# Pool blocks of a fused transformer kernel: order of the last two chunks, place of the bank copies, and spread of the top-k and shifted-sum work

**Profiler page.** The page is one execution under the profiler, slowest core; times in us unless marked ns, Lnnn a source line. Parts: engine busy times, 40 slices in busy tenths (PEclk is TensorE's granted clock), DMA queues, the critical chain, the costliest instruction groups (busy, mean ns, idle before and its releaser), DMA issues.

```text
span 2343.6 us, 31624 instructions
## 1 busy us (share of the span) xinstructions
PE 2325.7 (99%) x11386; PEld 1946.5 (83%) x11386; DVE 1544.2 (66%) x1962; ACT 1129.6 (48%) x1404; POOL 47.5 (2%) x61
## 2 busy tenths in 40 slices
PE   9999999999999999999999999999999999999998
PEld 8788888888888888888888888888888888888886
DVE  6587576867777777668656666677556456456557
ACT  6444545644445555544454444455444434444443
POOL 1000000000000000000100000000000000000000
PEclk9999999999999999999999999999999999999999
DMA  9556546666666666665699659955755655665644
GB/s 310 148 170 215 163 153 180 189 190 191 192 190 189 189 189 194 188 192 182 215 176 188 179 172 171 180 186 187 215 172 175 195 169 172 198 186 162 197 154 144
DMA packets 220322, 433.87 MB, mean 185 GB/s; under 512 B 13392, under 2 KB 13680, under 8 KB 219456
## 3 DMA queue, kind: packets, MB, share of 16 engines
q1 hardware_dynamic: 218256, 422.50, 62.9%
q0 software_dynamic: 1536, 9.75, 1.2%
q10 hardware_dynamic: 432, 0.30, 0.0%
HBM read 430.30 MB, written 2.11 MB: 185 GB/s over the span
## 4 chain that ended last, share of the span: by engine, by line
PE 97%; DVE 2%; ACT 1%; DMA 0%; issue 0%; SPq 0%; DVEq 0%; ACTq 0%
PE acc L536 75%; PE mix L536 19%; DVE w_lo L1537 1%; PE mix L603 0%; PE mix L681 0%; DMA raw<-in_w_in 0%; PE mix L935 0%; PE mix L957 0%; PE mix L697 0%; ACT w_hi L1037 0%; PE mix L712 0%; DVE tmp L1876 0%; DVE res L1550 0%; DVE arena L1884 0%; DVE res L2310 0%
## 5 line engine op out<-in xcount | busy, mean ns | idle before, releaser
L1537 DVE TENSOR_TENSOR w_lo<-raw,w_hi 128x1024 fp32r<-128x1024 f32 x788 | 961.1, 1223 | 568.9 <-ACT w_hi L1037 564.0
L1037 ACT ACTIVATE w_hi<-raw 128x1024 fp32r<-128x1024 f32 (+1 forms) x793 | 836.5, 1057 | 839.2 <-PE acc L536 646.6
L536 PE MATMUL acc<-w_hi,x_both 128*128 128x512 f32 x3040 | 973.2, 395 | 0.3 <-DVE z L1837 0.3
L536 PEld LDWEIGHTS acc<-w_hi,x_both 128*128 128x128 f32 x3040 | 570.8, 188 | 119.4 <-issue 1.4
L536 PE MATMUL acc<-w_lo,x_both 128*128 128x512 f32 x1520 | 591.7, 389 | 0.0
L536 PEld LDWEIGHTS acc<-w_lo,x_both 128*128 128x128 f32 x1520 | 285.8, 188 | 58.3 <-issue 1.4
L536 PE MATMUL acc<-x_both,w_hi 128*128 128x512 f32 (+2 forms) x960 | 322.5, 387 | 2.9 <-DVE z L1837 2.9
L536 PE MATMUL mix<-x_both,w_hi 128*128 128x512 f32 x768 | 267.0, 394 | 0.0
L536 PE MATMUL acc<-w_hi,y_hi 128*128 128x512 f32 x640 | 253.6, 396 | 2.3 <-DVE y_lo L1701 2.1
L536 PE MATMUL acc<-x_both,w_lo 128*128 128x256 f32 x912 | 250.8, 280 | 0.4 <-DVE w_lo L1537 0.4
L536 PE MATMUL acc<-w_hi,y_lo 128*128 128x512 f32 x640 | 249.4, 390 | 0.0
(11 more groups left out here) (220 smaller groups left out, 1469.4 us busy)
## 6 DMA issues: line engine op xcount, KB each, us to landing
raw<-in_ret_w_in SPq DMA_DIRECT2D x192, 512.0 KB, 4.2
raw<-in_w_up SPq DMA_DIRECT2D x176, 512.0 KB, 4.2
raw<-in_fox_w_in SPq DMA_DIRECT2D x128, 512.0 KB, 5.5
raw<-in_w_down SPq DMA_DIRECT2D x88, 512.0 KB, 3.6
raw<-in_w_in SPq DMA_DIRECT2D x79, 512.0 KB, 3.6
raw<-in_ret_w_out SPq DMA_DIRECT2D x64, 512.0 KB, 3.9
raw<-in_w_out SPq DMA_DIRECT2D x32, 512.0 KB, 3.8
raw<-in_fox_w_out SPq DMA_DIRECT2D x32, 512.0 KB, 4.3
```

Of the source, the lines that this page charges most:

```text
L536: return nc.tensor.matmul(o, l, r, start=start, stop=stop)
L1037: return nc.scalar.activation(o, i_, f, **kw)
L1537: V.tensor_tensor(lo, raw[:, g.base % RAW, :], hi, ALU.subtract).then_inc(lo_done, 1)
```

**Timings so far.**

| | us |
|---|---|
| median of 3 runs | 2347.74 |
| lowest, highest | 2345.84, 2348.54 |
| profiled execution: time | 2345.88 |
| profiled execution: span | 2343.6 |
| granted TensorE clock | 0.999 |
| PE busy | 2325.7 (99%) |
| DVE busy | 1544.2 (66%) |
| ACT busy | 1129.6 (48%) |
| DMA, mean over the span | 185 GB/s |

**Reference program.**

```python
z = rmsnorm(x, g) @ w_in                      # pool 1024 | q | k | v 1024 each | q_idx 16x64 | k_idx 64 | w_idx 16
# pool mixer: moving means over 2, 4, 8 and 16 tokens, one window per 256 columns
mean = (csum[:, 1:] - csum[:, lo]) / cnt
d    = mean - u                               # then one 256x256 matmul per group, times pool_scale
# indexer: 16 heads of 64, causal scores, the 64 best keys of each query
rel    = relu(einsum('bthd,bsd->bths', q_idx, k_idx))
iscore = einsum('bths,bth->bts', rel, w_idx)
_, sel = top_k(where(causal, iscore, neg), 64)
# attention over the selected keys; then w_out, an FFN, and the second block (forgetting attention, retention)
```

**Patch.** In each pool block the last two chunks are taken by halves: first half of chunk 6, first half of chunk 7, second half of chunk 6, second half of chunk 7. The bank copies move into the slots: the first pair of banks is copied and summed in slot 6 after its heads, the second in slot 7 ahead of its heads. The two slot loops of eight become one of sixteen. A top-k round (find the 8 largest, replace them) is cut in two half rounds, one a slot, so that the top-k takes slots 0 to 15 and not 0 to 7, and its mask is made in slot 16. The shifted sums move from slots 8 to 12 to slots 1 to 12, one operation a slot, and the pool matmuls from slots 11 to 18 to slots 14 to 21.

```diff
--- before.py
+++ after.py
@@ -84,7 +84,7 @@
 
 
 INDEX_AT = {5: (0, 1), 6: (2, 3), 7: (4, 5), 8: (6,), 9: (7, 8), 10: (9, 10), 11: (11, 12), 12: (13, 14), 13: (15,)}
-POOL_AT = 11
+POOL_AT = 14
 FIRST_HALF = L1_BLOCKS % 2
 
 
@@ -737,16 +737,11 @@
 
             def columns_block(g, free, banks, step, slot=0, phase=None, halved=False):
 
-                halves = (FIRST_HALF, 1 - FIRST_HALF)
-                for c in range(CH):
+                def part(c, order):
+
+                    at = (g.base + c) % SPLIT
                     by_k = phase == 0 and c < 2
-                    if not by_k:
-                        if phase is not None:
-                            pe.wait_ge(xt_lo, 8 * phase + c + 1)
-                        pe.wait_ge(lo_done, g.at(c + 1))
-                    at = (g.base + c) % SPLIT
-                    order = [(k, half) for half in halves for k in range(KC)]
-                    for n, (k, half) in enumerate(sorted(order) if by_k else order):
+                    for n, (k, half) in enumerate(order):
                         if by_k and n == 0:
                             pe.wait_ge(first_lo, 2 * c + 2)
                         if by_k and n == 2:
@@ -767,8 +762,25 @@
                             done = mm(o, w_hi[:, at, cols_of], x_both[:, :, kt, :], kt == 0, kt == KT - 1)
                             if kt == 0:
                                 mm(o[:, 0, :], w_lo[:, at, cols_of], x_hi[:, kt, :], False, False)
-                        if halved and c == CH - 1 and n == 1:
-                            done.then_inc(half_done, 1)
+                    return done
+
+                halves = [[(k, half) for k in range(KC)] for half in (FIRST_HALF, 1 - FIRST_HALF)]
+                for c in range(CH):
+                    if not (phase == 0 and c < 2):
+                        if phase is not None:
+                            pe.wait_ge(xt_lo, 8 * phase + c + 1)
+                        if not (halved and c == CH - 1):
+                            pe.wait_ge(lo_done, g.at(c + 1))
+                    if halved and c == CH - 2:
+                        part(c, halves[0])
+                        pe.wait_ge(lo_done, g.at(c + 2))
+                        part(c + 1, halves[0]).then_inc(half_done, 1)
+                        done = part(c, halves[1])
+                    elif halved and c == CH - 1:
+                        done = part(c, halves[1])
+                    else:
+                        order = halves[0] + halves[1]
+                        done = part(c, sorted(order) if phase == 0 and c < 2 else order)
                     done.then_inc(used, 1)
                     if phase == 1 and c + 4 < 8:
                         xt(1, c + 4)
@@ -1214,12 +1226,11 @@
                     act.wait_ge(rbc_mm, 1)
                     a_(rbc, acc[1][0][:, 0:S], ACT.Copy).then_inc(rbc_sb, 1)
 
-            def pool_low(b):
-
-                for n, half in enumerate((FIRST_HALF, 1 - FIRST_HALF)):
-                    f = 2 * half
-                    copy_low(pool_in[:, 4 * b + f:4 * b + f + 2, 2:S + 2], acc_banks[:, f:f + 2, :],
-                             (used, 26 + 8 * b) if n else (half_done, b + 1), half_copied)
+            def pool_low(b, n):
+
+                f = 2 * (FIRST_HALF, 1 - FIRST_HALF)[n]
+                copy_low(pool_in[:, 4 * b + f:4 * b + f + 2, 2:S + 2], acc_banks[:, f:f + 2, :],
+                         (used, 26 + 8 * b) if n else (half_done, b + 1), half_copied)
 
             first_block(0, Count(0))
             act.wait_ge(g_full, 16)
@@ -1230,17 +1241,18 @@
             a_(kwT[0:NARROW, :], acc[0][0][0:NARROW, 0:S], ACT.Copy).then_inc(drained[0], 1)
 
             def indexer(s):
+                if s % CH == CH - 1:
+                    pool_low(s // CH, 1)
                 for h in INDEX_AT.get(s, ()):
                     act.wait_ge(rel_mm, h + 1)
                     if h >= 2:
                         act.wait_ge(rel_add, h - 1)
                     a_(rel[:, h % 2, :], M[h % 2][:, 0:3 * P], ACT.Relu, scale=float(IDX_HEADS * IDX_DIM) ** -0.5)\
                         .then_inc(rel_sb, 1)
-
-            slots(Count(18), 8, indexer)
-            pool_low(0)
-            slots(Count(26), 8, indexer, 8)
-            pool_low(1)
+                if s % CH == CH - 2:
+                    pool_low(s // CH, 0)
+
+            slots(Count(18), 16, indexer)
 
             def pool_step(s):
                 t = s - POOL_AT
@@ -1818,6 +1830,8 @@
                         done = V.tensor_scalar(w_idx[:, t, :], M[2][:, t * IDX_HEADS:(t + 1) * IDX_HEADS], rs[:, t:t + 1],
                                                rs[:, t:t + 1], ALU.mult, ALU.mult)
                     link(done)
+                if s % CH == CH - 1:
+                    pool_sum(s // CH, 1)
                 for h in INDEX_AT.get(s, ()):
                     v.wait_ge(rel_sb, h + 1)
                     if h > 0:
@@ -1827,22 +1841,21 @@
                         done = V.scalar_tensor_tensor(isc[:, c], rel[:, h % 2, c], w_idx[:, t, h:h + 1], isc[:, c],
                                                       ALU.mult, ALU.add)
                     done.then_inc(rel_add, 1)
-
-            def pool_sum(b):
-
-                for n, half in enumerate((FIRST_HALF, 1 - FIRST_HALF)):
-                    f = 2 * half
-                    v.wait_ge(half_copied, 2 * b + n + 1)
-                    u = pool_in[:, 4 * b + f:4 * b + f + 2, 2:S + 2]
-                    V.tensor_tensor(u, acc_banks[:, f:f + 2, 0:S], u, ALU.add)\
-                        .then_inc(drained[(3 + b) % 2] if n else half_out, 1)
-                v.wait_ge(half_out, b + 1)
-                block_out(v, Count(3 + b))
-
-            slots(Count(18), 8, indexer)
-            pool_sum(0)
-            slots(Count(26), 8, indexer, 8)
-            pool_sum(1)
+                if s % CH == CH - 2:
+                    pool_sum(s // CH, 0)
+
+            def pool_sum(b, n):
+
+                f = 2 * (FIRST_HALF, 1 - FIRST_HALF)[n]
+                v.wait_ge(half_copied, 2 * b + n + 1)
+                u = pool_in[:, 4 * b + f:4 * b + f + 2, 2:S + 2]
+                V.tensor_tensor(u, acc_banks[:, f:f + 2, 0:S], u, ALU.add)\
+                    .then_inc(drained[(3 + b) % 2] if n else half_out, 1)
+                if n:
+                    v.wait_ge(half_out, b + 1)
+                    block_out(v, Count(3 + b))
+
+            slots(Count(18), 16, indexer)
 
             def topk(s):
 
@@ -1850,16 +1863,17 @@
                     v.wait_ge(rel_add, 16)
                     v.wait_ge(c_full, 16 * 5)
                     link(V.tensor_tensor(isc, isc, causal[:], ALU.add))
-                if s < 8:
+                if s < 16 and s % 2 == 0:
                     for t in range(TOK):
                         c = slice(t * P, (1 + 2 * t) * P)
                         done = V.max(top8[:, t, :], isc[:, c])
                     link(done)
+                elif s < 16:
                     for t in range(TOK):
                         c = slice(t * P, (1 + 2 * t) * P)
                         done = V.match_replace(isc[:, c], top8[:, t, :], isc[:, c], TAKEN)
                     link(done)
-                if s == 8:
+                if s == 16:
                     link(V.tensor_scalar(pen[:], isc, TAKEN * 0.9, NEG, ALU.is_gt, ALU.mult))
                     link(V.tensor_tensor(pen[:], pen[:], causal[:], ALU.min))
 
@@ -1889,20 +1903,29 @@
 
             def windows(s):
 
-                if s in (8, 10):
-                    b = (s - 8) // 2
-                    scaled(b)
-                    doubled(sum_odd, 8, pool_in[:, 4 * b:4 * b + 4, :], 2, 1)
+                if s == 1:
+                    scaled(0)
+                elif s == 2:
+                    doubled(sum_odd, 8, pool_in[:, 0:4, :], 2, 1)
+                elif s == 3:
+                    doubled(sum_even, 4, sum_odd, 8, 2, 2)
+                elif s == 4:
+                    less_mean(0, sum_odd, 8)
+                elif s == 5:
+                    less_mean(1, sum_even, 4)
+                elif s == 6:
+                    scaled(1)
+                elif s == 7:
+                    doubled(sum_odd, 8, pool_in[:, 4:8, :], 2, 1)
+                elif s == 8:
+                    doubled(sum_even, 4, sum_odd, 8, 2)
                 elif s == 9:
-                    doubled(sum_even, 4, sum_odd, 8, 2, 2)
-                    less_mean(0, sum_odd, 8)
-                    less_mean(1, sum_even, 4)
+                    doubled(sum_odd, 8, sum_even, 4, 4)
+                elif s == 10:
+                    doubled(sum_even, 4, sum_odd, 8, 8, 2)
                 elif s == 11:
-                    doubled(sum_even, 4, sum_odd, 8, 2)
-                    doubled(sum_odd, 8, sum_even, 4, 4)
+                    less_mean(2, sum_odd, 8)
                 elif s == 12:
-                    doubled(sum_even, 4, sum_odd, 8, 8, 2)
-                    less_mean(2, sum_odd, 8)
```

**Predicted.** The prediction took TensorE to set the pace around the change. From 2347.7 us it took 2.0 us at the gap and 0.6 us of other waits, 2.6 in sum, giving 2345.1 us, range 2342.6 to 2347.8.

**Effect.** Run time stayed within half a per cent, down by 0.22%.

| | before | after |
|---|---|---|
| median, us | 2347.45 | 2342.39 |
| lowest, highest, us | 2345.84, 2349.02 | 2342.12, 2342.95 |
| runs | 18 | 18 |
| profiled execution, us (span) | 2345.88 (2343.6) | 2342.27 (2340.0) |

The kernel became faster by 5.1 us: ratio 0.9978, 95% interval 0.9971 to 0.9986. Two things stand out beside the median. The times of before scatter over 3.2 us, those of after over 0.8 us. And the two profiled executions are only 3.6 us apart: the profiled execution of before is one of its quickest.

What follows compares the result with a forecast made beforehand.

Steps and rivals of the forecast that it cites:

- The gap between the pool blocks: Between the two pool blocks: TensorE's 2.9 us wait for the first bank add shrinks to about 0.9, 2.0 us gained.
- two waits, 0.55 and 0.35: At the pool block boundary: TensorE waits 0.55 us for the first bank add, 0.35 us for the second.
- the 0.3 us at the end of the second block: End of the second pool block: the 0.3 us left of the bank wait goes, since no heads stand there.
- the first half being complete a half chunk earlier: End of a pool block: the first pair of banks is complete 1.5 us earlier, its copy a slot earlier.
- The 24 chunks beside the top-k: Chunks beside top-k and sums: only the y_lo wait goes, 0.3 us of the 0.6 us counted with the second-block bank wait.
- the rest off the path: Top-k and windows: slots 1 to 12 lag TensorE by 1.4 us, which a lead of three chunks hides.
- The fear of crowded slots: VectorE's denser slots fall behind, TensorE waits for w_lo in several chunks, time 2353 us; slower by over 0.2%: chance 0.03.
- Both forecast gains: Bank waits: 2.0 us between the blocks and 0.3 at the second block's end; y_lo wait of the pool matmuls: 0.3.

**Why the change was worth 5 us where 2.6 were forecast.**

**Main cause, stated outright.** The time before has a stall of 2.90 us of TensorE between the two pool blocks, because the bank copies stood behind the last indexer heads in the program order of ScalarE and VectorE. The change puts them ahead of those heads. That gives back 2.7 us of waiting in the profiled executions, and it takes away what by the times followed the stall in most executions: TensorE worked at a granted clock of 0.50 (1.2 and not 2.4 GHz) through most of the next chunk, which cost 1.33 us in one profile and 1.55 us in another. About 1.0 us more comes from the 24 chunks behind. 2.7 + 1.4 + 1.0 = 5.1 us; measured were 5.06. With the bank copies alone moved ahead of the heads, the kernel took 2343.32 us, 4.2 us under the kernel before.

**The gap between the pool blocks: mechanism right, size nearly.** The prediction said that the 2.90 us would shrink to 0.9 in two waits, 0.55 and 0.35. They measured 0.43 and 0.27 us, and the whole bank stage, with the 0.3 us at the end of the second block, gave 2.68 us where 2.3 were forecast. Its reason was half wrong, though. It gave part of the gain to the first half being complete a half chunk earlier. With the old chunk order and only the copies moved ahead of the heads the kernel took 2343.32 us; with the reordered chunks as well, 2343.27. On balance the reorder earned nothing: it did not bring the first boundary forward, and only took away the 0.3 us at the end of the second block. The prediction had expected them to go because no heads stand there, but with the copies alone moved they stayed.

**The term that was missing: the clock behind the gap.** This is the step of the prediction that failed. Its sum took the price of the stall to be its length in one profile, 2.9 us, and put at nothing what TensorE pays behind it. The kernel with only the bank part took 2343.27 us, 4.2 under before, though the traces show 2.6 to 2.7 us less waiting. Profiled a second time, the unchanged kernel took 2348.01 us, and there the clock fell to 0.50 behind the same gap; in the first profile, of 2345.88 us, it stayed at 1.00. The mean granted clock of each execution, recorded to a thousandth, points the same way over many runs. It was 0.999 in 26 of 40 runs of the three kernels without the gap (the changed one, the bank part alone, the copies alone) and never below 0.998; in 70 runs of kernels with the gap it was 0.999 in 4 and 0.997 in 14. This is weak support: a fall of 3.4 us takes 0.0007 off the mean, and the stretch at half clock behind the last matmul, which every profile has, is 5.6 to 8.0 us long and so moves it by nearly as much. With eight useless matmuls in the gap and the restart at the same place it was 0.999 in 7 of 11 runs; that kernel took 2346.70 us beside 2347.49, a difference within the noise, and its trace holds 0.9 us of new delay far behind. The kernels without the gap scatter over 0.7 to 1.0 us, those with it over 1.9 to 3.3 us (the one with the gap filled over 1.3). The times of before hinted at it ahead of the result: the profiled execution of before stood 1.9 us under the median of its three runs, and the prediction started its sum from that median with waits from that profile. Of 66 runs of the kernel before, 13 lie under 2346.6 us and the others at 2347.2 and more, so the profile showed the rarer case. The share of 1.4 us is therefore inferred for the median: it is what the waits leave over, and it fits the two falls that were profiled.

In the Trainium skill, TensorE: Matmul & The Clock Gate, section "What's actually happening", the gate has two states, full and half clock, and the lower one comes with idleness; it adds that the number of slow matmuls at a kernel's start varies from one run to the next. The traces agree on the first: the clock fell only behind the 2.9 us gap and behind the last matmul of the kernel, and 1.00 and 0.50 are the only levels that hold for a whole stretch. The second shows here in the middle of a kernel: two profiles of the same one differ in their slow matmuls behind the same gap.

**The 24 chunks beside the top-k: the term was 0.3 us and measured 1.05.** The prediction counted the 0.3 us that the list of waits puts down to `y_lo`, and called the rest off the path. The stage gave 1.05 us (73.73 to 72.68 us from chunk 34 to chunk 58). Before, two of the pool matmuls were late, not one:

```profile
156.12 0.39 PE L536 MATMUL acc<-w_hi,x_both 128*128 128x512 f32 x1
156.83 1.10 PE L536 MATMUL mix<-arena 128*128 128x256 f32 x4 [0.32 <-DVE y_lo L1914]
...
160.31 0.39 PE L536 MATMUL acc<-w_hi,x_both 128*128 128x512 f32 x1
160.84 1.10 PE L536 MATMUL mix<-arena 128*128 128x256 f32 x4
```

Their starts came 0.71 and 0.53 us behind the preceding matmul, where 0.24 is the pace: 0.47 + 0.29 us, and each restart ran some 0.08 us longer, 0.92 in all of the 1.05. The list counts only the time in which no matmul's modelled span was open, and so showed 0.3 of it. The chain of waits, which ran through VectorE from 140 to 161 us, was the better sign. The fear of crowded slots did not come true: in the 33.1 us after the first of the 24 chunks VectorE was busy for 32.2 us, where the prediction had estimated that slots 1 to 12 ask 34.5, and TensorE waited there for no `w_lo`. But the spread was not what helped either. With the pool matmuls three slots later and nothing else changed, this stage took 72.77 us, with the whole spread 72.78.

**The time.** 2345.1 us was forecast, with a range from 2342.6; 2342.39 was measured, 0.2 us outside. Without the clock term the change would have stayed inside the range: 2347.45 less the 3.7 us of the two stages is 2343.8. Both forecast gains pointed the right way, and each was too small.

**Left open.** The runs of before form three groups, near 2346, 2347.5 and 2348.8 us. The clock's fall is shown for an execution of 2348.01 us and for one of the kernel with the spread alone; no execution of the highest group was profiled. Of 48 runs of before whose mean clock is on record, the eight of that group all had 0.997, the lowest value there is; that a longer or a second fall makes that group is a guess that no trace shows. Up to 0.6 us come and go ahead of the pool blocks, whatever the change (the heads of slot 5 start between 75.53 and 76.14 us). Why the clock falls in one execution and not in another, with the same gap, no run here shows.

**What to carry to other kernels.**

A stall of a few microseconds on the engine that sets the pace is priced by its length and by the clock at which the engine resumes; look at the granted clock in the stretch behind it, and compare the profiled execution's own time with the median before building a sum on that profile: a profile that is quicker than most runs leaves out what most runs pay. When several engines drain a buffer that gates the next block, put the drain ahead of other work in their program order first; here one move in one slot brought the whole gain at the banks, and the finer interleaving round it nothing. To size waits, compare starts of the same instruction across kernels, as the list of waits hides what overlaps the tail of a pipelined matmul.

**What the runs showed of the hardware.**

- Four profiles have the gap of 2.9 us. With TensorE idle for 2.89 us (84.15 to 87.04 us) the granted clock fell from 1.00 to 0.50 shortly before the restart in one of them, some 0.8 us after the restart in another, and not at all in the other two. It was back at 1.00 in the stretch from 90 us in the first and from 92 us in the second. At 0.50 a matmul of 512 columns took 0.63 us, at 1.00 it took 0.39.
- With 2.05 us of matmuls on a constant in that gap the clock was 1.00 behind it in the one profile, and the mean granted clock of an execution was 0.999 in 7 of 11 runs, against 4 of 70 with the gap unfilled.
- One profile with eight added matmul calls at 84 us has a stall of about 0.64 us at 1907 us, between two iterations of a loop, that none of the other seven profiles has: added instructions may cost more than the time they take. Whether it comes with them in every execution is not shown.
